# Interleaving the preparation of two tiles, and doubling per half of the heads, in an RWKV-7, convolution and MoE layer on eight cores

### What does this kernel compute?

```python
w_log = -softplus(-(w0 + tanh(xw) @ w_decay2)) - 0.5
decay = exp(-exp(w_log))
a = sigmoid(a0 + xa @ w_aaa2);  g = sigmoid(xg) @ w_gate2
kk = heads(k * k_k);  kk = kk / max(norm(kk), 1e-12)      # 16 heads of 64
k = k * (1 + (a - 1) * k_a)
# per token and head, S is 64 x 64:
sa = S @ (-kk)
S = S * decay + outer(sa, kk * a) + outer(v, k);  y = S @ r
...
bonus = sum(r * k * r_k) * v
```

### What does the change do?

The body of the tile loop becomes a generator that yields before each instruction. Tiles 2jp and 2jp+1 are advanced in turn, one instruction each. Odd tiles get six scratch tiles (tpB) and a row buffer of their own. Lp, Np and MT are cut from 16 heads to 8, and masks, identity add, doubling and the bf16 copy are done for heads 0 to 7 and then for heads 8 to 15. The arithmetic is the same.

```diff
+            tpB = [sbc("tpB%d" % i, [128, 512]) for i in range(6)]
...
-            Lp = [sbc("Lp%d" % i, [128, 16, 128]) for i in range(2)]
+            Lp = [sbc("Lp%d" % i, [128, 8, 128]) for i in range(2)]
...
-            rows_s = sbc("rows_s", [64, 128])
+            rows_s2 = [sbc("rows_s%d" % i, [64, 128]) for i in range(2)]
...
-                for j in range(8):
+                def tile_gen(j):
                     jc = slice(j * 128, (j + 1) * 128)
                     if j % 2 == 0:
                         xr, xk, xv = tp[0], tp[1], tp[2]
                         xrk, xkk, xvk = "xr", "xk", "xv"
+                        lw, av, kk, ksq, tk, cs = tp[3:9]
+                        klw, kav, kkk, kksq, ktk, kcs = "lw", "av", "kk", "ksq", "tk", "cs"
                     else:
                         xr, xk, xv = ld[0], ld[1], ld[2]
                         xrk, xkk, xvk = "xr2", "xk2", "xv2"
+                        lw, av, kk, ksq, tk, cs = tpB
+                        klw, kav, kkk, kksq, ktk, kcs = "lw2", "av2", "kk2", "ksq2", "tk2", "cs2"
+                    yield
                     load_xs(j, 128, bi, c0, n, sample, xr[:, 0:n], 0, xrk)
+                    yield
                     load_xs(8 + j, 128, bi, c0, n, sample, xk[:, 0:n], 1, xkk)
...
+                            yield
+                            kb.op("act", lambda e, pt=pt: e.activation(out=rows_s2[j % 2][:, 0:128], in_=psR[pt][0:n, 0:128], func=AF.Copy),
+                                  reads=[("psR", pt)], writes=[("rows_s", j % 2)])
+                            yield
+                            kb.dma("sp", RW_d[qi, :, jc], rows_s2[j % 2][:, 0:128], reads=[("rows_s", j % 2)], writes=["RW"])
+                for jp in range(4):
+                    gs_ = [tile_gen(2 * jp), tile_gen(2 * jp + 1)]
+                    while gs_:
+                        for g_ in list(gs_):
+                            try:
+                                next(g_)
+                            except StopIteration:
+                                gs_.remove(g_)
...
                     for g8 in range(2):
                         h0 = 8 * g8
-                        for (kind, dstA, mname, wkeys) in [("rb", RB_, "m_ui", ["RB"]),
-                                                           ("l0", Lp[0], "m_sl", [("Lp", 0, 2 * g8), ("Lp", 0, 2 * g8 + 1)]),
-                                                           ("n0", Np[0], "m_su", [("Np", 0, 2 * g8), ("Np", 0, 2 * g8 + 1)])]:
+                        for (kind, dstA, mname, wkeys, off) in [("rb", RB_, "m_ui", ["RB"], h0),
+                                                                ("l0", Lp[0], "m_sl", [("Lp", 0, 0), ("Lp", 0, 1)], 0),
+                                                                ("n0", Np[0], "m_su", [("Np", 0, 0), ("Np", 0, 1)], 0)]:
...
-                    cur = 0
-                    for it in range(6):
...
-                        for hq in range(4):
+                        cur = 0
+                        for it in range(6):
...
+                            for hq in range(2):
```

More of the change, by code:

```diff
@@ L511, in build @@
             KK_ = sbc("KK_", [128, 16, 2, 128], BF16); RB_ = sbc("RB_", [128, 16, 128], BF16)
-            Lp = [sbc("Lp%d" % i, [128, 16, 128]) for i in range(2)]
-            Np = [sbc("Np%d" % i, [128, 16, 128]) for i in range(2)]
-            MT = [sbc("MT%d" % i, [128, 16, 128]) for i in range(2)]
+            Lp = [sbc("Lp%d" % i, [128, 8, 128]) for i in range(2)]
+            Np = [sbc("Np%d" % i, [128, 8, 128]) for i in range(2)]
+            MT = [sbc("MT%d" % i, [128, 8, 128]) for i in range(2)]
             MTb = sbc("MTb", [128, 16, 128], BF16)
@@ L581, in build @@
                     gdst = g_s[:, j, :] if sample else g16[:, j, 0:n]
+                    yield
                     kb.op("act", lambda e, pg=pg, gdst=gdst: e.activation(out=gdst, in_=psR[pg][:, 0:n], func=AF.Copy),
                           reads=[("psR", pg)], writes=["g16"])
+                    yield
                     kb.op("dve", lambda e: e.tensor_scalar_mul(out=kk[:, 0:n], in0=xk[:, 0:n], scalar1=pc(P, "k_k", j)),
-                          reads=["P", xkk], writes=["kk"])
+                          reads=["P", xkk], writes=[kkk])
@@ L586, in build @@
+                    yield
                     kb.op("act", lambda e: e.activation(out=ksq[:, 0:n], in_=kk[:, 0:n], func=AF.Square),
-                          reads=["kk"], writes=["ksq"])
+                          reads=[kkk], writes=[kksq])
                     pn = nxt()
+                    yield
                     kb.mm_group([lambda e, pn=pn: e.matmul(psR[pn][:, 0:n], lhsT=cc("blk1"), rhs=ksq[:, 0:n],
-                                                          start=True, stop=True)], reads=["C", "ksq"], writes=[("psR", pn)])
+                                                          start=True, stop=True)], reads=["C", kksq], writes=[("psR", pn)])
@@ L591, in build @@
+                    yield
                     kb.op("act", lambda e, pn=pn: e.activation(out=ksq[:, 0:n], in_=psR[pn][:, 0:n], func=AF.Ln, bias=1e-24),
-                          reads=[("psR", pn)], writes=["ksq"])
+                          reads=[("psR", pn)], writes=[kksq])
+                    yield
                     kb.op("act", lambda e: e.activation(out=ksq[:, 0:n], in_=ksq[:, 0:n], func=AF.Exp, scale=-0.5),
-                          reads=["ksq"], writes=["ksq"])
+                          reads=[kksq], writes=[kksq])
@@ L595, in build @@
+                    yield
                     kb.op("dve", lambda e: e.tensor_tensor(out=kk[:, 0:n], in0=kk[:, 0:n], in1=ksq[:, 0:n], op=ALU.mult),
-                          reads=["kk", "ksq"], writes=["kk"])
+                          reads=[kkk, kksq], writes=[kkk])
+                    yield
                     kb.op("dve", lambda e: e.tensor_scalar(out=tk[:, 0:n], in0=av[:, 0:n], scalar1=pc(P, "k_a", j),
                                                           scalar2=pc(P, "k_a", j), op0=ALU.mult, op1=ALU.subtract),
-                          reads=["av", "P"], writes=["tk"])
+                          reads=[kav, "P"], writes=[ktk])
@@ L600, in build @@
+                    yield
                     kb.op("dve", lambda e: e.scalar_tensor_tensor(out=xk[:, 0:n], in0=tk[:, 0:n], scalar=1.0, in1=xk[:, 0:n],
-                                                                   op0=ALU.add, op1=ALU.mult), reads=["tk", xkk], writes=[xkk])
+                                                                   op0=ALU.add, op1=ALU.mult), reads=[ktk, xkk], writes=[xkk])
+                    yield
                     kb.op("dve", lambda e: e.scalar_tensor_tensor(out=tk[:, 0:n], in0=xr[:, 0:n], scalar=pc(P, "r_k", j),
@@ L603, in build @@
                                                                    in1=xk[:, 0:n], op0=ALU.mult, op1=ALU.mult),
[L604 removed]
+                          reads=[xkk, xrk, "P", ktk], writes=[ktk])
                     pb = nxt()
+                    yield
                     kb.mm_group([lambda e, pb=pb: e.matmul(psR[pb][:, 0:n], lhsT=cc("blk1"), rhs=tk[:, 0:n],
[L607 removed]
+                                                          start=True, stop=True)], reads=["C", ktk], writes=[("psR", pb)])
@@ L611, in build @@
                     if not sample:
+                        yield
                         kb.op("act", lambda e: e.activation(out=v16[:, j, 0:n], in_=xv[:, 0:n], func=AF.Copy),
                               reads=[xvk], writes=["v16"])
+                        yield
                         kb.op("dve", lambda e: e.tensor_tensor_scan(out=cs[:, 0:n], data0=m01[:, 0:n], data1=lw[:, 0:n],
                                                                    initial=0.0, op0=ALU.mult, op1=ALU.add),
-                              reads=["m01", "lw"], writes=["cs"])
+                              reads=["m01", klw], writes=[kcs])
@@ L617, in build @@
                         eP, eN, ePm = ksq, tk, lw
+                        yield
                         kb.op("dve", lambda e: e.tensor_tensor(out=ePm[:, 0:n], in0=cs[:, 0:n], in1=lw[:, 0:n], op=ALU.subtract),
-                              reads=["cs", "lw"], writes=["lw"])
-                        kb.op("act", lambda e: e.activation(out=ePm[:, 0:n], in_=ePm[:, 0:n], func=AF.Exp, scale=-E05), reads=["lw"], writes=["lw"])
+                              reads=[kcs, klw], writes=[klw])
+                        yield
@@ L621, in build @@
+                        kb.op("act", lambda e: e.activation(out=ePm[:, 0:n], in_=ePm[:, 0:n], func=AF.Exp, scale=-E05), reads=[klw], writes=[klw])
+                        yield
                         kb.op("act", lambda e: e.activation(out=eP[:, 0:n], in_=cs[:, 0:n], func=AF.Exp, scale=-E05),
-                              reads=["cs"], writes=["ksq"])
+                              reads=[kcs], writes=[kksq])
+                        yield
```

(87 more changed lines are left out.)

50 lines of the change are left out of this document (10 added, 40 removed).

### Where does the old version spend its time?

One profiled execution on the slowest core, in us unless ns is written; L12 is line 12 of the kernel. 1 busy time (PEld: TensorE's weight loads), 2 busy tenths in 40 slices (PEclk: granted clock), 3 DMA queues, 4 the chain that ended last, 5 costly groups with the idle time before them and its releaser, 6 DMA issues.

```text
span 9345.5 us, 104802 instructions; the slowest of 8 cores (9204.1 to 9345.5 us)
## 1 busy us (share of the span) xinstructions
PE 6161.8 (66%) x34465; PEld 3337.3 (36%) x34465; DVE 3149.3 (34%) x4184; ACT 1953.8 (21%) x3387; POOL 1269.8 (14%) x1269
## 2 busy tenths in 40 slices
PE   2776377386475574000666649998888888888884
PEld 1333166175273363000232333333333333333332
DVE  0211233433433332355333332223333333333334
ACT  0322333333333333000111111111111111111111
POOL 1211000000000000122000012212222222222220
PEclk9888588587687686555888857779989999999997
DMA  9222100100000000899311131112211112211112
GB/s 154 92 87 69 37 1 3 32 1 12 23 1 19 16 1 10 69 100 88 70 46 40 44 77 28 25 17 38 32 28 28 28 28 37 33 28 28 28 28 74
DMA packets 686093, 374.47 MB, mean 40 GB/s; under 512 B 411046, under 2 KB 610487, under 8 KB 685531
## 3 DMA queue, kind: packets, MB, share of 16 engines
q0 software_dynamic: 457008, 171.80, 16.4%
q1 hardware_dynamic: 228555, 195.97, 7.3%
HBM read 452.40 MB, written 90.73 MB: 58 GB/s over the span
## 4 chain that ended last, share of the span: by engine, by line
PE 58%; DMA 14%; DVE 12%; ACT 7%; issue 7%; POOL 2%; DVEq 0%; ACTq 0%; SPq 0%; POOLq 0%
PE psO L1185 12%; PE psM L1152 11%; PE psM L1155 10%; DMA op<-RW_d 5%; PE psR L741 5%; PE psR L724 4%; DMA P_d<-stg 3%; PE psR L733 3%; PE psD L970 3%; POOL heT L1166 2%; PE psP L383 1%; PE psD L947 1%; DMA SG_d<-stb 1%; DVE he L1163 1%; PE psM L1143 1%
## 5 line engine op out<-in xcount | busy, mean ns | idle before, releaser
L1185 PE MATMUL psO<-heT,wxd 128*128 128x512 bf16 (+1 forms) x5200 | 1096.4, 369 | 398.7 <-POOL heT L1166 379.9
L1152 PE MATMUL psM<-hfA,wxg 128*128 128x512 bf16 (+1 forms) x5200 | 1105.1, 358 | 5.2 <-DMA wxg<-w_eg 1.2
L1155 PE MATMUL psM<-hfA,wxu 128*128 128x512 bf16 (+1 forms) x5200 | 1081.8, 353 | 0.0
L1166 POOL TENSOR_TENSOR heT<-gsb,he 128x512 bf16<-128x512 f32 (+1 forms) x640 | 687.1, 1076 | 2652.8 <-DVE he L1163 2176.0
L1190 DVE TENSOR_TENSOR acc<-psO,acc 128x512 f32<-128x512 f32 (+1 forms) x1320 | 789.8, 598 | 700.3 <-PE psO L1185 586.6
L1163 DVE TENSOR_TENSOR he<-psM,sG 128x512 f32<-128x512 f32 (+1 forms) x640 | 382.8, 598 | 1730.5 <-PE psM L1155 1675.2
L1185 PEld LDWEIGHTS psO<-heT,wxd 128*128 128x128 bf16 x5200 | 467.6, 103 | 1027.1 <-issue 686.3
L1155 PEld LDWEIGHTS psM<-hfA,wxu 128*128 128x128 bf16 x5200 | 457.9, 100 | 526.7 <-issue 148.7
L1152 PEld LDWEIGHTS psM<-hfA,wxg 128*128 128x128 bf16 x5200 | 440.0, 101 | 548.7 <-issue 224.4
L383 PE MATMUL psP<-hT,wi 128*128 128x512 bf16 (+2 forms) x2360 | 476.8, 362 | 201.0 <-ACT raw L399 89.4
L1160 ACT ACTIVATE sG<-psM 128x512 f32<-128x512 f32 (+1 forms) x650 | 340.0, 523 | 1212.1 <-PE psM L1152 1207.1
(11 more groups left out here) (275 smaller groups left out, 6078.2 us busy)
## 6 DMA issues: line engine op xcount, KB each, us to landing
wxg<-w_eg POOLq DMA_DIRECT2D x65, 512.0 KB, 10.2
wxu<-w_eu POOLq DMA_DIRECT2D x65, 512.0 KB, 12.1
wxd<-w_ed POOLq DMA_DIRECT2D x65, 512.0 KB, 13.8
op<-RW_d POOLq DMA_DIRECT2D x128, 256.0 KB, 6.7
P_d<-stg SPq DMA_DIRECT2D x104, 256.0 KB, 2.5
op<-RW_d SPq DMA_DIRECT2D x32, 512.0 KB, 7.7
wi<-w_in POOLq DMA_DIRECT2D x14, 1024.0 KB, 85.9
tp<-P_d SPq DMA_DIRECT2D x56, 256.0 KB, 3.0
```

What stands on the lines that cost most here:

```text
L1152: kb.mm_group([(lambda e_, k=k, pg_=pg_, sl=sl: e_.matmul(psM[pg_][:, 0:n], lhsT=wg_[sl][:, k, mc], rhs=hfA[:, k, cs_], start=(k == 0), st ...
L1155: kb.mm_group([(lambda e_, k=k, pu_=pu_, sl=sl: e_.matmul(psM[pu_][:, 0:n], lhsT=wu_[sl][:, k, mc], rhs=hfA[:, k, cs_], start=(k == 0), st ...
L1166: kb.op("pool", lambda e_, gsl=gsl, ts_=ts_, gi=gi, mi=mi: e_.tensor_tensor(out=heT[gi][mi][:, 0:n], in0=gsb[gsl][:, 0:n], in1=he32[ts_][: ...
L1185: fns.append(lambda e_, sl=sl, mi=mi, gi=gi, oo=oo, first=first, lastm=lastm: e_.matmul(psO[oo][:, 0:n], lhsT=wd_[sl][:, mi, oc], rhs=heT[ ...
```

### How long did it take before?

| | us |
|---|---|
| median of 5 runs (lowest, highest) | 9481.67 (9276.56, 9816.42) |
| the profiled execution's own time, beside its span | 9346.64, 9345.5 |
| busy PE / DVE / ACT / POOL in the span | 6161.8 / 3149.3 / 1953.8 / 1269.8 |
| stretch 1648 to 1852 (204 us: one block's preparation, with parts of its neighbours): busy PE / DVE / ACT, granted clock | 57.82 / 82.46 / 75.57, 0.51 |
| stretch 3620 to 3860 (240 us, sample preparation): busy PE / DVE / ACT, granted clock | 39.09 / 45.69 / 53.54, 0.51 |
| scans (line 614), 32 of them, first and last start | 1030.0, 3153.4 |
| row copies (line 652), 40 of them, first and last start | 3662.6, 3802.4 |

### What happened to the run time?

New time over old: 0.983, so faster.

| | before | after |
|---|---|---|
| median of the runs in us (lowest, highest; runs) | 9317.0 (9196.62, 9816.42; 10) | 9164.81 (9084.29, 9657.45; 6) |
| ratio after/before, 95% interval | | 0.983 (0.975 to 0.991) |
| the profiled execution: slowest core's span, granted clock | 9345.5, 0.81 | 9091.7, 0.83 |
| first scan to first state operation of the sample block, median of 8 cores | 2799.5 | 2692.0 |
| of that, up to the first row copy | 2633 | 2565.5 |

What follows compares the result with a forecast made beforehand. It took a chain through PE, ACT and DVE, no engine full, to set the time, with TensorE the bound in the doubling. Terms -150 - 40 + 40 = -150 us (1.6%) gave 9250 us, range 9080 to 9480 us.

Steps and rivals of the forecast that it cites:

- likeliest case within 2%: Whole kernel: time changes by no more than 2% either way, chance 0.59; faster by over 2% had 0.35.
- Prompt blocks: Tile preparation in lockstep: a pair takes about 30.5 us for 40.7; over 16 pairs -160 us, less 10: -150 us.
- 10 us, came to 30.5 us for a pair: Tile preparation: a pair costs one chain plus 10 us that the twin inserts on ACT, DVE and TensorE.
- reserve against rough handovers: Tile preparation: two of a pair's four table loads, 1.28 us each, go as well, kept as reserve.
- 10 us for tails at the ends of the blocks: Tile preparation: 10 us taken off the 160 us gain of 16 pairs, for tails at block ends.
- Sample block: Row copies: two buffers and pairing halve the compute chain, stores still follow each other on one key: -40 us, not -80.
- Split doubling: Doubling: second half's masks stand behind the first half's drain, then TensorE runs at lower clock; 16 chunks, +40 us.
- 1.5 us of lower clock: Doubling, each chunk: TensorE leaves the gap at lower clock, eight matmuls taking 2.04 us against 1.06; about 1.5 us.
- about 1 us of drain: Doubling, each of 16 chunks: second half's mask evictions wait behind the first half's drain, costing about 1 us.
- the same matmuls in the same order: Doubling: the split leaves TensorE's matmuls and their order unchanged.
- The strongest way to the other side: Doubling: a quarter of each chunk's at lower clock, +18 us a chunk, +290 us in all; kernel 100 us slower, 9580 us.

### Why was the prediction right, and where its terms were off?

The forecast was a gain of 1.6% with a likeliest case within 2%; measured was 1.7% (0.9 to 2.5%). The direction and the mechanisms held. That the two numbers lie so close is partly luck: in the stretch that the change touches, from the first scan of the first prompt block to the first state operation of the sample block, 150 us less were foretold and 107.5 measured, since one gain was put 30 us too low and the one cost 74 us too low.

**The cause of the gain** is that two tiles now share every wait between engines in tile preparation. A pair takes 29.29 us where two single tiles took 40.66. With the pairing alone, and the old doubling, the stretch took 2580.5 us for 2799.5, 219 us less; with the whole change it took 2692.0 us, 107.5 less.

**Prompt blocks, foretold -150 us, measured -180.** The forecast added up what the second tile inserts into the first one's chain, 10 us, came to 30.5 us for a pair, and counted the two saved table loads only as a reserve against rough handovers. With two table loads put back, so that a pair had as many as two tiles before, it took 32.43 us. So the chain was put 1.9 us too short, and the saved loads, 3.1 us, more than made up for it. The 10 us for tails at the ends of the blocks don't show: 16 pairs at 11.4 us are 182 us, and 180 were measured.

**Sample block, foretold -40, measured -40.** The forecast gave no sum for this number; its reason holds. Two row buffers don't free the stores as long as all share one key for their destination, since a store then waits for the one before it. With one key for even and one for odd tiles the row copies spread over 74 us in place of 100, and the stretch lost another 26 us.

**Split doubling, foretold +40, measured +114.** With the split alone, and tiles prepared one by one, the stretch took 2913.4 us for 2799.5. Of the cost for each of the 16 chunks of 128 tokens, 2.5 us were foretold (1 us of drain, 1.5 us of lower clock) and 7.1 measured (114 / 16; 7.7 in the one chunk read closely). The step that failed was "about 1 us of drain": it left no room for the mask evictions of the second half, DVE work of 4.4 us, as if they had always stood in TensorE's way and only changed their place. Most of them had not. In the kernel before, TensorE starts the doubling at 2068.04 while DVE still has four evictions and four identity adds to do, which end at 2073.9 under the doubling's first groups. Split, each half waits for its own last eviction (3.57 and 3.78 us). In the chunk read closely the parts are: 14.53 us up to the doubling for 15.13 (-0.6), 5.26 us between the halves, where no doubling matmul runs (+5.3), and 39.19 + 38.58 us for the two halves against 74.76 (+3.0). So the drain of 1 us was 4.7. Of the 3.0 us, 2.4 are the lower clock behind the wait between the halves, for which 1.5 were foretold: with useless matmuls in that wait the second half took 36.15 us for 38.58. The kernel before began its doubling at the lower clock too (2.04 us for the matmuls of four heads, 1.06 further on), so the wait ahead of the first half adds little. Nor was it "the same matmuls in the same order", since the halves now go one after the other; but with the masks of all heads put back ahead of the doubling, and the halves still in turn, the stretch took 2584.7 us, 107 less than with the whole change. The order itself costs at most the 4 us between that and the 2580.5 of the pairing alone.

**The clock.** The forecast had the lower clock behind the wait between the halves, and there the first three groups, each the matmuls of four heads, took 5.25 us for 3. That it follows from TensorE's wait is shown by filling it with 24 useless fp32 matmuls, behind which the first group took 1.06 us for 2.05. The strongest way to the other side, a quarter of the doubling at the lower clock, did not come: the fourth group takes 1.20 us and the fifth 1.06.

**The sum.** -180 - 40 + 114 = -106 us, against 107.5 measured in the stretch, 1.2% of 9300 us. The interval of the whole kernel's ratio (0.975 to 0.991, 80 to 230 us) holds that. The 50 us between it and the middle of the interval were not found in the code: the expert stage took 3448 us before on core 4, at clock 0.97, and 3451 us after on core 7. In the two profiles the first scan itself starts at 1021 to 1064 us before and at 1007 to 1035 after, behind code that is nearly all the same, so part of the 50 us may be chance ahead of the stretch; that is not shown. The predicted 9250 us was put between the lowest time of before less the gain (9130) and its median of five less the gain (9330); the measured median, 9164.81, lies nearer to the first.

The split of the buffers looks like the price of the pairing, since the second tile's scratch finds no room beside Lp, Np and MT of 16 heads. It need not be paid: the scratch fits into Lp1 and Np1 themselves, which are idle in that stage. That version is the one with 2580.5 us.

### What carries over to other kernels?

Where a chain runs through several engines and none is full, a second independent chain in lockstep costs little more than its own instructions (here 12 us on a chain of 20.33, with as many table loads, and 9 with two fewer): add up what it inserts on each engine, and count saved table loads as part of the gain. When room for it must be found, look for buffers that are idle in that stage before cutting a loop of another stage in two. When a loop is cut, ask which work of another engine used to run under the loop: here 4.7 us of it came to light in each chunk, and a restart of TensorE at its lower clock came with it.

### What did the runs show of the hardware?

- TensorE came back at its lower clock after a wait of 3.8 us between the halves of the doubling (granted clock 0.50, 2.05 us for four heads' matmuls, against 1.06), ahead of which it had been busy at the full clock (1.00); useless matmuls in that wait kept it at the full one. The Trainium skill ("TensorE: Matmul & The Clock Gate", section "What's actually happening") also ties the lower clock to idle time of the engine; the trace agrees.
- Filler matmuls must not outlast the wait: 24 fp32 ones of 128 x 128 took 5.6 us for 3.8, and gave back two thirds of what the clock had gained (1.6 of 2.4 us in the chunk read).
- Row copies whose stores to DRAM wait for each other came 1.87 us apart (3606.73 to 3616.08 us for five steps, a store 1.8 us from issue to landing); with the stores in two independent files they came 1.2 us apart (3593.02 to 3600.29 for six). The rest of the 100 and 74 us for all 40 is preparation between the pairs.
